# Layer 1's mixer started from its own queries, and a modulation chunk moved from VectorE's feed-forward to TensorE's norm

## The chip, the cores and the metric

The kernel runs as one program on all 8 cores of one Trainium2 chip (two dies of four cores). Each core computes everything it needs for 64 query tokens: four cores the latent sequence of 256 tokens, two cores the context sequence of 128, two repeat such work. Nothing is exchanged between cores; they share the memory's bandwidth. The time is that of the slowest core, in device microseconds (us).

## The reference

The model has two layers of width 1024. Each layer has a mixer and a SwiGLU feed-forward; both are fed by a root-mean-square norm whose result is scaled and shifted by values that a condition vector gives (six chunks of 1024 per layer, the "modulation"), and both are added back through a gate from the same chunks.

```python
def adaln(cond, w, b):                       # per layer: 1024 -> 6 x 1024
    m = jax.nn.silu(cond) @ w + b
    return jnp.split(m, 6, axis=-1)          # shift1, scale1, gate1, shift2, scale2, gate2

# per layer
h = rms_norm(x, norm1_g[l]) * (1.0 + sc1) + sh1
out = mixer(h)                               # layer 0: HGRN2 + mLSTM; layer 1: windowed GQA + latent attention
x = x + g1 * out
h = rms_norm(x, norm2_g[l]) * (1.0 + sc2) + sh2
x = x + g2 * swiglu(h, ffn_w1[l], ffn_w3[l], ffn_w2[l])

# layer 1's projections of h, columns of one w_in: 
qc, kc, vc, cq, ckv, kr = split_cols(h @ w_in, (512, 128, 128, 384, 256, 32))
```

In layer 1, qc and cq are needed for a core's own 64 tokens alone; kc, vc, ckv and kr for all tokens. cq and ckv are normed again and projected (w_uq, w_uk, w_uv) to the heads of the latent attention. The last chunk of layer 1, g2, is needed only at the very end, for the gate of the last feed-forward.

## The kernel before, in words

**Tiles.** Activations of all tokens lie as features by tokens: X is 8 tiles of 128 x 256, float32. A product with all tokens is done as three float32r matmuls of a high and a low part (h_hi, h_lo by w_hi, w_lo): the helpers `three`, `features` and `first_features`, lines 605 to 607. ScalarE (ACT) writes a weight's high part (line 1380), and GpSimd (POOL) and VectorE (DVE) share its low part in pieces of 128 x 512 (line 592, `vector_share` says how many VectorE takes). There are two homes (`SPLIT`) for the parts of a weight unit, so a unit is split when the unit two before it has been used. Products for a core's own 64 tokens (`wide`, line 647) take the float32 weights as they are loaded, with no split.

**Weights.** `plan_units` lists all weight units, of up to 1 MiB, in the order in which SyncE (SP) loads them. SP walks this list, waits for each unit's buffer and issues the load (line 1333). Six buffers `raw0` to `raw5` are used in turn; a raw buffer is free when its unit's low parts have been made (or, without a split, when PE has used it). Further places are `far0` to `far3`, `part` and `late0` to `late6`, which lie over memory of earlier phases. What waits in SP's list holds up every load behind it.

**Modulation.** 48 units of two 128-row pieces of `ada_w` give the twelve chunks. PE does 28 of them early (`strips`, line 730, eight matmuls with 32 columns each, two records apiece in the trace). The last 20, five chunks, are "vada" units: ACT's queue loads them into three places `vada_raw`, VectorE multiplies and adds them up (lines 1975 to 1981) beside layer 0's feed-forward, 16 in the up projections and four in the down projections, and PE sums the partial sums over partitions with ones (`vada_total`, line 748). `far1` lies over the third of these places and receives in1 5, the columns of w_in for cq: SP waits there for the count of all 20.

**Around the change.** Layer 0's down projections run in four pairs of output tiles, each of three weight units and 132 matmuls (`DOWN0_ROWS`). VectorE adds each tile to X and gathers its squares (`residual`, lines 1934 to 1949). `stat(2)` sums the squares on PE (line 787), ACT makes the scale (lines 1395, 1398), and VectorE and ACT make h tile by tile (lines 1880, 1410, 1873). PE then starts layer 1 with ckv and kc over all tokens, then kr, vc, cq and qc; the core's own queries (`queries` into XQ, `query_norm` into hq) are made by VectorE after all tiles of h. Transposes back and forth, rotations, norms and the keys (`nope`) follow, then the scores (line 1122). The last stage, `query_ffn`, streams the last 33 units of 1 MiB through `wide`.

## Time and profile before

| | |
|---|---|
| Time, median of 2 runs | 646.77 us (645.16 to 648.38) |
| Profiled execution | 649.58 us; its slowest core, 6, spans 647.7 us |
| Spans of the cores | 631.2 to 647.7 us |
| PE busy, core 6 | 562.2 us (87%) |
| DVE, ACT, POOL busy | 381.3, 228.5, 252.9 us |
| Moved by DMA | 164.01 MB, mean 253 GB/s |
| Chain that ended last | PE 55%, DMA 18%, DVE 17% |

The profile is one execution on the slowest core; times in it count from the span's start. A busy PE need not be PE at its full rate: the granted clock tells at which share of its full clock it ran, 1.0 for 2.4 GHz and 0.5 for 1.2 GHz, and between them for a mean over both. The idle time of an engine says something only where the chain of waits runs through it.

### The profile page before, as it was taken

The numbers are of one execution on the slowest core, as the hardware profiler recorded it, in microseconds if no ns is written. First come the engines' busy times: TensorE is split into PE (matmuls) and PEld (weight loads), VectorE is DVE, ScalarE is ACT, GpSimd is POOL, SyncE is SP. The second block draws the span as 40 slices with busy tenths as digits, with TensorE's granted clock in tenths as the row PEclk, the third lists the DMA queues.
The fourth block names the chain that finished last, engine by engine and source line by source line (L and its number), as shares of the span: only waits on it lengthen the run. The fifth ranks groups of instructions, "written<-read, shape, count | busy, mean of one in ns | idle before, by whom it ended". The sixth has DMA issues, their size and how long they took to land.

```text
span 647.7 us, 10938 instructions; the slowest of 8 cores (631.2 to 647.7 us)
## 1 busy us (share of the span) xinstructions
PE 562.2 (87%) x4432; PEld 468.4 (72%) x4432; DVE 381.3 (59%) x664; ACT 228.5 (35%) x377; POOL 252.9 (39%) x188
## 2 busy tenths in 40 slices
PE   1568999699999889898999989999496999989982
PEld 0328888598888669698999979998395866456630
DVE  0547698999943868848877875466128843220001
ACT  0016423522356734353443434232234534310200
POOL 0001867839777208444534443765357300000000
PEclk9968999799999999999999979999797999999996
DMA  7989788466639779879999999991999289999990
GB/s 222 315 268 287 243 244 259 126 209 213 229 131 276 245 213 328 258 236 291 312 300 302 326 282 276 286 291 41 296 253 229 83 284 334 312 308 313 325 364 19
DMA packets 102495, 164.01 MB, mean 253 GB/s; under 512 B 5735, under 2 KB 71086, under 8 KB 102190
## 3 DMA queue, kind: packets, MB, share of 16 engines
q1 hardware_dynamic: 91344, 136.78, 67.6%
q10 hardware_dynamic: 11102, 26.54, 13.6%
q8 instruction: 35, 0.57, 0.4%
q14 instruction: 14, 0.11, 0.1%
HBM read 161.70 MB, written 1.61 MB: 252 GB/s over the span
## 4 chain that ended last, share of the span: by engine, by line
PE 55%; DMA 18%; DVE 17%; ACT 3%; issue 3%; POOL 1%; SPq 1%; DVEq 0%; ACTq 0%; POOLq 0%
PE banks L605 10%; PE banks L607 10%; PE banks L606 10%; PE banks L647 8%; DMA raw<-in_ffn_w 7%; DMA raw<-in_ada_w 6%; DMA late<-in_ffn_w 3%; DVE Kd L2178 2%; DVE Qd L2178 2%; PE banks L707 2%; PE banks L723 2%; PE banks L917 2%; PE banks L709 2%; PE banks L708 2%; DMA vada_raw<-in_ada_w 2%
## 5 line engine op out<-in xcount | busy, mean ns | idle before, releaser
L592 POOL TENSOR_TENSOR w<-raw,w 128x512 fp32r<-128x512 f32 x167 | 238.4, 1455 | 262.6 <-ACT w L1380 262.4
L605 PE MATMUL banks<-h_hi,w 128*128 128x256 f32 (+1 forms) x600 | 176.3, 294 | 14.5 <-DVE h_lo L1873 4.9
L606 PE MATMUL banks<-h_lo,w 128*128 128x256 f32 (+1 forms) x600 | 172.3, 287 | 0.0
L607 PE MATMUL banks<-h_hi,w 128*128 128x256 f32 (+1 forms) x600 | 172.2, 287 | 0.0
L1380 ACT ACTIVATE w<-raw 128x2048 fp32r<-128x2048 f32 (+3 forms) x62 | 109.9, 1775 | 104.7 <-PE banks L607 64.5
L605 PEld LDWEIGHTS banks<-h_hi,w 128*128 128x128 f32 (+1 forms) x600 | 117.0, 195 | 21.6 <-issue 14.6
L606 PEld LDWEIGHTS banks<-h_lo,w 128*128 128x128 f32 (+1 forms) x600 | 117.2, 195 | 0.2
L607 PEld LDWEIGHTS banks<-h_hi,w 128*128 128x128 f32 (+1 forms) x600 | 117.0, 195 | 0.2
L592 DVE TENSOR_TENSOR w<-raw,w 128x512 fp32r<-128x512 f32 x62 | 53.6, 899 | 37.0 <-ACT w L1380 36.7
L605 PE MATMUL banks<-u_hi,w 128*128 128x256 f32 x176 | 51.1, 291 | 12.4 <-POOL w L592 9.6
L730 PE MATMUL banks<-raw,cond 128*32 128x256 f32 x448 | 35.6, 445 | 22.3 <-DMA raw<-in_ada_w 22.3
L606 PE MATMUL banks<-u_lo,w 128*128 128x256 f32 x176 | 50.5, 287 | 0.0
L607 PE MATMUL banks<-u_hi,w 128*128 128x256 f32 x176 | 50.5, 287 | 0.0
L605 PEld LDWEIGHTS banks<-u_hi,w 128*128 128x128 f32 x176 | 34.4, 195 | 13.8 <-POOL w L592 9.8
L730 PEld LDWEIGHTS banks<-raw,cond 128*32 128x32 f32 x448 | 13.2, 122 | 36.7 <-DMA raw<-in_ada_w 17.8
L1977 DVE SCALAR_TENSOR_TENSOR banks<-vada_raw,cond,banks 128x1024 f32<-128x1024 f32 x30 | 38.5, 1285 | 0.6
L606 PEld LDWEIGHTS banks<-u_lo,w 128*128 128x128 f32 x176 | 34.4, 195 | 0.0
L607 PEld LDWEIGHTS banks<-u_hi,w 128*128 128x128 f32 x176 | 34.3, 195 | 0.0
L1994 DVE TENSOR_TENSOR uf<-sa,banks 128x256 f32<-128x256 f32 x22 | 9.2, 417 | 34.5 <-issue 29.1
L707 PE MATMUL banks<-w,h_hi 128*128 128x512 f32 x64 | 25.7, 402 | 0.0
L709 PE MATMUL banks<-w,h_lo 128*128 128x512 f32 x64 | 25.0, 391 | 0.0
L708 PE MATMUL banks<-w,h_hi 128*128 128x512 f32 x64 | 25.0, 390 | 0.0
(390 smaller groups left out, 867.4 us busy)
## 6 DMA issues: line engine op xcount, KB each, us to landing
raw<-in_ffn_w SPq DMA_DIRECT2D x39, 1024.0 KB, 16.9
raw<-in_ada_w SPq DMA_DIRECT2D x28, 1024.0 KB, 10.7
vada_raw<-in_ada_w ACTq DMA_DIRECT2D x20, 1024.0 KB, 10.7
raw<-in_w_in_even SPq DMA_DIRECT2D x18, 1024.0 KB, 9.1
late<-in_ffn_w SPq DMA_DIRECT2D x9, 1024.0 KB, 17.0
part<-in_ffn_w SPq DMA_DIRECT2D x8, 1024.0 KB, 18.3
far<-in_ffn_w SPq DMA_DIRECT2D x7, 1024.0 KB, 13.8
raw<-in_w_out_even SPq DMA_DIRECT2D x4, 1024.0 KB, 12.7
```

The costliest lines, as they stand in the source:

```text
L592: eng.tensor_tensor(low_part(s)[:, at:to], whole_raw(u, at, to), high(s)[:, at:to].bitcast(F32), ALU.subtract).then_inc(S[done], 1)
L605: pe.matmul(out, s_hi, m_hi, start=first and j == 0, stop=False)
L606: pe.matmul(out, s_hi, m_lo, start=False, stop=False)
L607: mm = pe.matmul(out, s_lo, m_hi, start=False, stop=last and j == len(terms) - 1)
L647: mm = pe.matmul(wide_out[0][TQ * half:TQ * half + TQ, to:to + cols], x, w[:, k, at:at + cols], start=n < 2, stop=n >= len(terms) - 2, ski ...
L707: pe.matmul(halves_out[c][:, :], h_hi[:, 4 * i + k, t], w1, start=i == 0 and k == 0, stop=False)
L708: pe.matmul(halves_out[c][:, :], h_hi[:, 4 * i + k, t], w2, start=False, stop=False)
L709: mm = pe.matmul(halves_out[c][:, :], h_lo[:, 4 * i + k, t], w1, start=False, stop=i == 1 and k == 3)
L730: mm = pe.matmul(out[32 * g:32 * g + 32, 0:256], cond[:, 2 * i + k, :], w[:, k, 256 * g:256 * g + 256], start=i == 0 and k == 0, stop=i == ...
L1380: act.activation(high(s)[:, 0:n], whole_raw(u), ACT.Copy)\
L1977: ins = dve.scalar_tensor_tensor(so_far[:, :], w, c, so_far[:, :], ALU.mult, ALU.add)
L2178: mul = lambda o, a, b: dve.tensor_tensor(o, a, b, ALU.mult)
```

## The change

The last modulation chunk (layer 1's g2, four units) is no longer summed by VectorE in layer 0's down projections. PE does it with `strips` around `stat(2)`: two of the units are kept in two of the `vada_raw` places (loaded from ACT's queue), two come as ordinary units in SP's list, behind in1 3. So the count of vada units falls from 20 to 16, all in the up projections. In1 5 goes ahead of in1 0 and in1 1 in the list. VectorE makes the queries first, half of XQ after the fourth and eighth residual, and the rest ahead of h; PE starts the mixer with cq and qc, and then ckv; kc, kr and vc follow. VectorE takes two of in1 3's low pieces, ahead of the last residual; POOL leaves in1 2's alone until h is complete; ACT makes in1 2's and in1 4's high parts inside the norm. The list of homes for the last units (`turn_of`) is put in another order, and the cache is loaded two units sooner.

```diff
-ADA_PLACES = {..., "norm1": 2, "ffn0": 20}
+ADA_PLACES = {..., "norm1": 2, "ffn0": 16, "norm2": 4}
...
-    return 4 if name == "in0" and i < 2 else 2 if (name == "up0" and i >= 2) or (name == "out0" and i == 3) else 1 if name == "down0" else 0
+    return 4 if name == "in0" and i < 2 else 2 if (name, i) == ("in1", 3) or (name == "up0" and i >= 2) or (name == "out0" and i == 3) else 1 if name == "down0" else 0
...
-    for k, i in enumerate((0, 1, 5)):
+    for k, i in enumerate((5, 0, 1)):
         add("in1", 1, DT, 256, i)
         down0(6 + k, 7 + k)
     down0(9, 12)
     add("in1", 1, DT, 256, 3)
+    ada("norm2", 2)
     add("in1", 1, DT, 256, 2)
...
-                turn_of = [RAW, in_3, in_2, for_uk, in_4, *range(RAW + 1, first_of_w), first_of_w + later,
+                turn_of = [RAW, last_ada, *range(RAW + 1, first_of_w), in_2, in_4, for_uk, first_of_w + later,
...
+            def kept_modulation(i):
+                n = kept[i]
+                pe.wait_ge(vada_in[i], 16 * ((VADA + 2 - i) // 3 + 1))
+                mm = strips(ada_bank(n), n % 4, vada_raw[:, i, :].rearrange("p (k n) -> p k n", k=2))
+                mark(mm, ("ada", n))
...
+            kept_modulation(0)
             stat(2)
+            kept_modulation(1)
+            modulation("norm2", 2)
...
-            first_features([("ckv", 0), ("ckv", 1), ("kc",)], [(in1(3), 0), (in1(3), P), (in1(2), 0)], 24)
+            wide(("cq",), ...)
+            wide(("qc",), ...)
+            first_features([("ckv", 0), ("ckv", 1)], [(in1(3), 0), (in1(3), P)], 24)
+            dense.was_read(pe, ("cq",))
+            back("cq", (P, TQ), cq_tok)
+            dense.was_read(pe, ("qc",))
+            back("qc", (P, P), qc_tok)
+            features(("kc",), in1(2), 0)
...
             features(("vc",), in1(2), P)
...
+            columns_to(12)
...
+                if units[u][:2] == ("in1", 2):
+                    pool.wait_ge(S["h_ready"], 24 + DT)
...
+                if n == 2:
+                    split_to(split_index[number[("in1", 4)]] + 1)
...
+            norm(2, 24, {3: take_cq, DT - 1: take_qc})
...
+            def query_norm(scale):
+                for g in range(2):
+                    ins = dve.tensor_tensor(hq[:, 4 * g:4 * g + 4, :], by_half[:, g],
+                                            scale.unsqueeze(1).to_broadcast([P, 4, TQ]), ALU.mult)
+                step(ins)
                 for m in range(DT):
+                    dve.tensor_scalar(hq[:, m, :], hq[:, m, :], gain[:, 2, m:m + 1], mod[:, 1, m:m + 1],
+                                      ALU.mult, ALU.add).then_inc(S["hq_ready"], 1)
...
+                    if m == DT - 1:
+                        low_share("in1", 3)
...
                     residual(("down", l, m), 2 * l + 2, l, m, 5)
+                    if m in (4, DT - 1):
+                        queries((by_half[:, m // 5], X[:, m // 5 * 4:m // 5 * 4 + 4, :]))
...
+            dve.wait_ge(S["rstd_ready"], 3)
+            queries((rstd_q[:, :], rstd[:, 0, :]))
+            query_norm(rstd_q[:, :])
             norm(2, 24, None)
+            take_rows(11)
...
             gains(3)
+            biases_to(12)
             dve.wait_ge(S["cache_ready"], 1)
```

SP's list of loads from the end of layer 0's first two down pairs on. `ffn_w2` are down units, `w_in_odd` the columns of layer 1's projections (in1). Before:

```order
L1333 DMA far2<-in_w_in_odd 128x8x128 x2
L1333 DMA raw1<-in_ffn_w2 128x8x256
L1333 DMA far3<-in_w_in_odd 128x8x128 x2
L1333 DMA raw2<-in_ffn_w2 128x8x256
L1333 DMA far1<-in_w_in_odd 128x8x256
L1333 DMA raw3<-in_ffn_w2 128x6x256
L1333 DMA raw4<-in_ffn_w2 128x8x256
L1333 DMA raw5<-in_ffn_w2 128x8x256
L1333 DMA raw0<-in_ffn_w2 128x6x256
L1333 DMA raw1<-in_w_in_odd 128x8x256
L1333 DMA raw2<-in_w_in_odd 128x8x256
L1331 DMA raw3<-in_w_in_odd 128x8x32
```

After:

```order
L1353 DMA far1<-in_w_in_odd 128x8x256
L1353 DMA raw1<-in_ffn_w2 128x8x256
L1353 DMA far2<-in_w_in_odd 128x8x128 x2
L1353 DMA raw2<-in_ffn_w2 128x8x256
L1353 DMA far3<-in_w_in_odd 128x8x128 x2
L1353 DMA raw3<-in_ffn_w2 128x6x256
L1353 DMA raw4<-in_ffn_w2 128x8x256
L1353 DMA raw5<-in_ffn_w2 128x8x256
L1353 DMA raw0<-in_ffn_w2 128x6x256
L1353 DMA raw1<-in_w_in_odd 128x8x256
L1353 DMA raw2<-in_ada_w 128x2x1024
L1353 DMA raw3<-in_ada_w 128x2x1024
```

The 256-column unit into `far1` (in1 5) moves up by four places, and two modulation units come behind in1 3; in1 2, into `raw4`, is the next row.

PE from the last down matmul on; `sq` are the sums of squares, `hq` the core's own queries. Before:

```order
L607 MATMUL banks<-u_hi,w 128x256
L761 MATMUL banks<-const,ada_row 128x128 x2
L787 MATMUL banks<-sq,const 128x256 x2
L605 MATMUL banks<-h_hi,w 128x256
L606 MATMUL banks<-h_lo,w 128x256
L607 MATMUL banks<-h_hi,w 128x256
```

After:

```order
L614 MATMUL banks<-u_hi,w 128x256
L737 MATMUL banks<-vada_raw,cond 32x256 x8
L802 MATMUL banks<-sq,const 128x256 x2
L737 MATMUL banks<-vada_raw,cond 32x256 x8
L737 MATMUL banks<-raw,cond 32x256 x16
L654 MATMUL banks<-far,hq 64x256
L654 MATMUL banks<-raw,hq 64x128
L654 MATMUL banks<-far,hq 64x256
```

Four modulation units (L737; x8 is one) stand around the square sums, and cq (`far` and `raw` by `hq`) is what follows, where the features of all tokens stood.

VectorE from the seventh tile's squares on. Before:

```order
L592 TENSOR_TENSOR w3<-raw0,w1 128x512
L1949 SCALAR_TENSOR_TENSOR X<-banks0,mod,X 128x256
L1936 TENSOR_TENSOR sq<-X 128x256
L1937 TENSOR_TENSOR sq<-sq 128x256
L1949 SCALAR_TENSOR_TENSOR X<-banks1,mod,X 128x256
L1944 TENSOR_TENSOR sq<-X 128x256
L1838 TENSOR_TENSOR mod<-banks2,ada_b_col 128x2x4
L1880 SCALAR_TENSOR_TENSOR ht<-X,gain,rstd 128x256 x2
L1873 SCALAR_TENSOR_TENSOR h_lo<-ht,mod,h_hi 128x256
L1880 SCALAR_TENSOR_TENSOR ht<-X,gain,rstd 128x256
```

After:

```order
L1959 TENSOR_TENSOR sq<-sq 128x256
L599 TENSOR_TENSOR w2<-raw1,w0 128x512 x2
L1971 SCALAR_TENSOR_TENSOR X<-banks1,mod,X 128x256
L1966 TENSOR_TENSOR sq<-X 128x256
L1949 TENSOR_SCALAR XQ<-X,const 128x4x64
L1950 SCALAR_TENSOR_TENSOR XQ<-X,const,XQ 128x4x64 x3
L1949 TENSOR_SCALAR rstd_q<-rstd,const 128x64
L1950 SCALAR_TENSOR_TENSOR rstd_q<-rstd,const,rstd_q 128x64 x3
L1937 TENSOR_TENSOR hq<-XQ,rstd_q 128x256 x2
L1941 TENSOR_SCALAR hq<-hq,gain,mod 128x64 x8
L1906 SCALAR_TENSOR_TENSOR ht<-X,gain,rstd 128x256 x2
L1899 SCALAR_TENSOR_TENSOR h_lo<-ht,mod,h_hi 128x256
```

Between the last squares and the first tile `ht` of h now stand the gathering of the queries and their norm, eighteen operations; two low pieces stand ahead of the last residual.

## Rows read from the trace of the kernel before

**Rows 1.** All cores: span, and mean granted clock of TensorE.

```profile
core 5: 645.9 us, clock 0.954
...
core 6: 647.7 us, clock 0.953
```

**Rows 2.** Stretches of core 6: us, PE, PEld, DVE, ACT, POOL busy, clock, DMA share, GB/s.

```profile
408.85:424.74 15.89, 15.89 (x138) 15.87 (x134) 6.35 (x11) 5.74 (x4) 9.93 (x8) 1.00 0.97 281
...
424.74:442.08 17.34, 16.08 (x135) 15.68 (x132) 11.30 (x14) 5.33 (x3) 11.26 (x9) 1.00 0.72 216
...
442.08:455.18 13.10, 11.61 (x96) 11.43 (x96) 8.39 (x11) 1.91 (x1) 6.23 (x5) 1.00 0.31 77
...
455.18:464.80 9.62, 0.00 (x1) 0.00 (x1) 0.69 (x1) 2.13 (x2) 1.82 (x2) 0.75 1.01 287
...
464.80:471.75 6.95, 6.95 (x40) 6.82 (x44) 2.71 (x4) 2.55 (x2) 5.44 (x4) 0.61 1.04 342
...
488.14:496.06 7.92, 1.59 (x7) 0.62 (x5) 6.08 (x8) 4.13 (x6) 7.92 (x7) 0.88 0.72 156
...
496.06:507.18 11.12, 11.12 (x74) 10.99 (x75) 10.66 (x25) 3.70 (x8) 1.76 (x2) 0.78 0.88 275
...
507.18:530.05 22.87, 22.40 (x166) 18.07 (x163) 12.90 (x36) 11.93 (x37) 5.24 (x4) 1.00 0.45 141
...
571.15:612.28 41.13, 40.69 (x394) 27.17 (x394) 4.79 (x14) 4.66 (x12) 0.00 (x0) 1.00 1.00 319
...
612.28:635.12 22.84, 20.69 (x89) 6.96 (x89) 0.00 (x1) 1.56 (x2) 0.00 (x0) 1.00 0.79 298
```

**Rows 3.** The chain of waits in order of time: start, us, engine, tile.

```profile
449.16 12.23 DMA raw<-in_ffn_w
```

**Rows 4.** Timeline of SP's DMA issues: start, us, line, tiles.

```profile
426.32 2.46 SPq L1333 DMA_DIRECT2D raw<-in_ffn_w  x1
...
448.69 0.37 SPq L1333 DMA_DIRECT2D far<-in_w_in_odd  x1
...
449.16 12.29 SPq L1333 DMA_DIRECT2D raw<-in_ffn_w  x4
```

**Rows 5.** Timeline of VectorE (DVE) around the end of the down phase and the norm.

```profile
447.93 0.74 DVE L1981 SCALAR_TENSOR_TENSOR hq<-vada_raw,cond,banks 128x512 f32<-128x512 f32 x1
...
449.10 0.42 DVE L1936 TENSOR_TENSOR sq<-X 128x256 f32<-128x256 f32 x1
...
450.02 0.69 DVE L592 TENSOR_TENSOR w<-raw,w 128x512 fp32r<-128x512 f32 x1
...
488.99 0.48 DVE L1949 SCALAR_TENSOR_TENSOR X<-banks,mod,X 128x256 f32<-128x256 f32 x1
...
492.19 2.21 DVE L1880 SCALAR_TENSOR_TENSOR ht<-X,gain,rstd 128x256 f32<-128x256 f32 x2 [1.74 <-ACT rstd L1398]
...
498.13 0.48 DVE L1880 SCALAR_TENSOR_TENSOR ht<-X,gain,rstd 128x256 f32<-128x256 f32 x1
...
504.07 0.88 DVE L1928 SCALAR_TENSOR_TENSOR XQ<-X,const,XQ 128x256 f32<-128x256 f32 x2
...
504.87 0.28 DVE L1928 SCALAR_TENSOR_TENSOR rstd_q<-rstd,const,rstd_q 128x64 f32<-128x64 f32 x1
```

**Rows 6.** Stretches of core 5: hole and what follows it.

```profile
455.60:463.60 8.00, 0.02 (x1) 0.00 (x0) 0.69 (x1) 1.48 (x1) 1.80 (x2) 0.82 0.99 294
...
463.61:470.10 6.49, 6.48 (x44) 6.24 (x44) 2.91 (x4) 3.29 (x3) 4.64 (x4) 0.69 1.00 310
```

**Rows 7.** Groups of PE instructions by line, 260 to 300 us: count, busy, mean ns.

```profile
L730 PE MATMUL banks<-raw,cond 128*32 128x256 f32 x32 | 2.1, 385 | 0.0
```

**Rows 8.** Groups of PE instructions by line, 514 to 523.5 us.

```profile
L647 PE MATMUL banks<-far,hq 128*64 128x256 f32 x48 | 7.3, 382 | 0.0
```

**Rows 9.** Timeline of GpSimd (POOL) from 485 us.

```profile
485.96 10.98 POOL L592 TENSOR_TENSOR w<-raw,w 128x512 fp32r<-128x512 f32 x8 [3.06 <-ACT w L1380]
```

**Rows 10.** Timeline of SP's DMA issues, the last stage's late units.

```profile
564.55 2.68 SPq L1333 DMA_DIRECT2D late<-in_ffn_w  x4
```

More of the change, by code:

```diff
@@ L347, in build @@
         by_token = of_x[:, FT * TQ:FT * TQ + 512]
+        of_kn = kn[:].rearrange("p j t -> p (j t)")
+        cq_tok, qc_tok, v_features = (of_kn[:, 2 * P * i:2 * P * i + 2 * P] for i in range(3))
         x_tok, g2_row, y_g, y = (of_hi[:, 512 * i:512 * i + 512] for i in range(4))
@@ L536, in build @@
         first_vada = ada_units("ffn0")[0] // 4
+        kept = list(ada_units("norm2"))[:2]
         vada_at = {n: f for f, n in VADA_AT_UP.items()} | {n: FT + m for m, n in VADA_AT_DOWN.items()}
@@ L543, in build @@
             fetch_at.setdefault(("up", at) if at < FT else ("down", at - FT), []).append(n)
+        for n in range(2):
+            fetch_at.setdefault(("down", n), []).append(VADA + n)
         block = ctx.enter_context(nc.Block())
@@ L654, in wide, with back @@
                         release[u] = (S["half_used"], marks[("unit", u)])
-            def back(key, blocks):
-                turn(misc, ("back", key), [(i * P, by_token[0:rows, i * P:(i + 1) * P]) for i, rows in enumerate(blocks)])
+            def back(key, blocks, src=by_token):
+                turn(misc, ("back", key), [(i * P, src[0:rows, i * P:(i + 1) * P]) for i, rows in enumerate(blocks)])
             def first_features(keys, places, ready, first=0, end=DT):
@@ L1156, in _ @@
             release[in1(4)] = (dense.done, dense.at[("kr",)] + 1)
-            square_sums("ckv_norm", sq, 0)
+            square_sums("cq_norm", cq_sq, 2)
             features(("vc",), in1(2), P)
-            wide(("cq",), [(half, in1(5 + half), k, 0, (2 - half) * P, hq[:, k, :], 0) for k in range(DT) for half in range(2)],
-                 lambda k: pe.wait_ge(S["hq_ready"], k + 1))
-            dense.was_read(pe, ("vc",))
-            turn(misc, ("v",), [(c * P, rt[:, 0, c * P:(c + 1) * P]) for c in range(NCH)])
+            columns_to(12)
             pe.wait_ge(S["odd_in"], 16)
@@ L1168, in _ @@
             rotate(("rot", 0), turn_s, kT[:, 0:T], T)
-            wide(("qc",), [(half, in1(half), k, 0, 2 * P, hq[:, k, :], 0) for k in range(DT) for half in range(2)])
-            dense.was_read(pe, ("cq",))
-            back("cq", (P, TQ))
+            dense.was_read(pe, ("vc",))
+            turn(misc, ("v",), [(c * P, v_features[:, c * P:(c + 1) * P]) for c in range(NCH)])
             misc.was_read(pe, ("rep",))
@@ L1391, in evacuate, with norm @@
                 act.activation(dst, src(bk), func, **kw).then_inc(ring.read(key), 1)
-            def norm(n, base):
+            def norm(n, base, between=None):
                 bk = misc.filled(act, ("stat", n))
@@ L1411, in norm @@
                                    bias=mod[:, l, 8 * k + m:8 * k + m + 1]).then_inc(S["hhi_ready"], 1)
+                    if between is not None and m in between:
+                        between[m]()
             def token_rstd(n):
@@ L1454, in ffn @@
                     fetch_vada(("down", m))
-                split_to(split_index[number[("in1", 4)]] + 1)
             def query_ffn(l):
@@ L1672, in _ @@
             ffn(0)
-            norm(2, 24)
             def take(key, dst):
@@ L1722, in _ @@
                 square(sq[:, k, :], ckvf[:, k, :])
+            split_unit("uv", 1)
+            bk = misc.filled(act, ("back", "cq"))
+            act.activation(cqf[:, 0:3:2, :], bk[:, 0:P].rearrange("p (g t) -> p g t", g=2), ACT.Copy)
+            act.activation(cqf[:, 1, :], bk[:, P:P + TQ], ACT.Copy).then_inc(misc.read(("back", "cq")), 1)
+            misc.was_read(act, ("back", "cq"))
+            for k in range(3):
+                square(cq_sq[:, k, :], cqf[:, k, :])
+            evacuate(misc, ("back", "qc"), two_tiles(qc), two_blocks)
             bk = misc.filled(act, ("cache",))
@@ L1735, in _ @@
             act.activation(mask_r[:, 1, :], cst("mla_mask"), ACT.Copy).then_inc(S["masks_ready"], 1)
-            split_unit("uv", 1)
+            take(("kr",), krr[0:32, :])
+            root("cq_norm", 0, 3 * P)
             for k in range(2):
```

81 lines of the change are left out of this document (31 added, 50 removed).

## The prediction, made before the changed kernel was run

> **What bounds the kernel now.** I read the span of every core first, then the order of time around layer 0's feed-forward, layer 1's norm and the last stage. The slowest cores are 6 and 5 [rows 1]; the profiled execution took 649.58 us for core 6's 647.7 us span, 2.81 us above the median of 646.77, so sums are made on core 6 and scaled by 646.77/649.58 = 0.9957 at the end.
>
> The stretches of core 6 [rows 2] show where PE stands idle late in the program. A pair of down projections without disturbance is the first stretch: 15.89 us, PE busy throughout at the full granted clock of 1.00. Four such pairs would be 63.56 us; from 408.85 to 488.14, where the next stretch of the rows after the down phase begins, they take 79.29. The 15.7 us between are, to within 0.2: 17.34 - 16.08 = 1.26 before the second pair, 13.10 - 11.61 = 1.49 before the third, 9.62 us with nothing on PE from 455.18, 6.95 us for the 36 matmuls behind that hole (a quarter of a pair's 132, so 4.33 us; the granted clock there is 0.61), and 0.57 for the ones-matmuls of the vector engine's last chunk, which end the pieces at 472.24.
>
> What ends the hole is a transfer: in the chain of waits a load of layer 0's down weights takes 12.23 us from 449.16 [rows 3]. Its queue says why it started so late. SP issued a down unit at 426.32 and nothing more until 448.69, when the columns for layer 1's queries (in1 5) went out, and only then the down units behind them [rows 4]. In the code in1 5 waits until VectorE has used all 20 of its modulation units; the last piece of that sum begins at 447.93 and takes 0.74 [rows 5], and in1 5 goes out as it ends. In these 20 us the DMA engines ran dry: 77 GB/s, share 0.31, in the stretch from 442.08 [rows 2]. So **a wait in SP's queue on VectorE, not the weights' bandwidth, makes the hole.** Core 5 has the same hole with 8.00 us, and behind it 6.49 us for the same 36 matmuls and half of the ones-matmuls at a clock of 0.69 [rows 6], where 4.33 + 0.28 would do: 1.88 lost.
>
> **The change, part by part.** (a) The wait. The count drops to 16 and in1 5 goes ahead of the other two. The sixteenth unit is used inside the up projections, before 408.85, so SP finds it done. The down units then depend on bandwidth and on raw buffers, each free once the low pieces six units back are made. From about 409 there are some 16 MiB to bring up to and with in1 2: an estimated 1.5 on the way already, 3 of query columns, 5.5 of down units 6 to 11, 1 of in1 3, 4 of modulation and 1 of in1 2. At the 281 GB/s of the first stretch [rows 2], 3.73 us each, this takes 60 us, to 469. Down unit 8, the first that was late, has 9.25 MiB up to its end (1.5, 3, two modulation units, 2.75 of down units): 443.5, against a split wanted at about 445, one unit before its use in the third pair less the 2.75 us of (b). It is close, but the hole goes: 9.62. With it goes the reduced clock behind it: 6.95 - 4.33 = 2.62.
>
> Here a rule may be weighed. The stretch behind the hole is at 0.61 and the hole itself at 0.75 [rows 2]. The Trainium skill, "TensorE: Matmul & The Clock Gate", section "Terms", puts the penalty at the throttled time times one minus the clock's share; with both stretches counted that would be 10.2 us x 0.5 = 5.1 us, and the sum would fall by 2.5 us more. The row decides: 2.62. (10.2 is from the same rows: a mean of 0.61 over 6.95 us is 5.4 us at the lower level, one of 0.75 over 9.62 is 4.8, and in those 4.8 PE had nothing to run.)
>
> (b) VectorE loses four modulation units in the down phase, so a bank is read in time before pairs two and three: 1.26 + 1.49, and PE loses the 0.57. Nothing else is on PE there. Sum of (a) and (b) on core 6: 9.62 + 2.62 + 1.26 + 1.49 + 0.57 = 15.6; on core 5, with the same stalls: 8.00 + 1.88 + 2.75 + 0.57 = 13.2. Below this lies a hole that half stays (8 us saved); nothing above it, as the pairs are then at PE's pace.
>
> (c) The norm and the mixer, counted from the end of the last down matmul E (488.14 before). Before, the hole to the first feature is 7.92 us, with 1.59 busy, and the scores start at 530.05 [rows 2]: E + 41.9. After:
> - In1 3's two low pieces are new on VectorE ahead of the last residual: 2 x 0.69 [rows 5], so it begins at E + 0.85 + 1.4 = E + 2.25. From there to the norm's first product it was 492.19 - 488.99 = 3.2 [rows 5]: the scale is ready at E + 5.4.
> - PE runs the four moved units: 32 records, two units, took 2.1 us [rows 7], so 1.07 each. One lies before the square sums, where PE idles anyway; three end at about E + 7.4.
> - VectorE gathers half of the queries while PE and ScalarE make the scale: four operations of 0.44 (0.88 for two), hidden. Then the scale's four at 0.28, two products at 0.42 and the first scaled tile: E + 7.6 [rows 5]. So PE starts the queries at E + 7.6, 0.3 us earlier than the features before.
> - The key features' tiles come behind, 0.48 for a product and as much for its low part [rows 5], so the last stands at about E + 17. Cq and qc cover that: 7.3 us [rows 8], to E + 14.9; the two ckv features, 48 matmuls at 0.12, end at E + 20.7.
> - What follows is what was there: 22.87 us [rows 2] less 7.3 for the queries and 0.47 idle, with kc's 24 matmuls (2.9) and the transposes of the last chunk (0.4) added: 18.4, so E + 39.1.
> - Two waits I can see cost about 2 us: VectorE now stands at the last chunk's columns, which PE makes only behind vc, and behind them stand the compressed keys' scale and low parts, for which ScalarE and then PE's values turn wait. Scores at E + 41.1, 0.8 earlier.
>
> POOL leaves in1 2 until the norm is done. Before, its eight pieces took 10.98 us beside the norm, and the norm's first two products 2.21 us where later ones took 0.48 [rows 5, 9]. That slowdown goes, and is in the figures above. Bounds of (c): 2.8 us gained with no waits, 4 us lost if the queries run at the clock of the stretch from 496.06 (0.78, where 72 matmuls took 11.12 us for 8.7) and ScalarE, which takes cq in the middle of the norm, is held up. I take 0.8, nearest to the rows.
>
> (d) The homes. Four output units and the first three of the last feed-forward find a home earlier, so up to 13 us more of transfers are done by the middle of the attention. It buys nothing: late3 and the 19 units behind it in SP's list still wait for the last attention values, at 564.55 [rows 10]. From 571.15 PE is busy 40.69 of 41.13 us, and 20.69 of 22.84 in the down part, idle only for its last transfers [rows 2]; both ends hang on the attention's end and move with it. The two loads that go from ScalarE's queue to SP's I cost at nothing: the same bytes on DMA engines that ran dry here before.
>
> **Sum.** Core 6: 15.6 + 0.8 = 16.4, a span of 631.3. Core 5: 13.2 + 0.8 = 14.0, from 645.9 to 631.9 [rows 1], now the slowest. Plus the 1.9 us around the span (649.58 - 647.7) 633.8, times 0.9957: **631 us**, 2.4% below. About 2% (12.9 us, so 633.8) is what a measurement can tell from no change.
>
> **The rivals.**
> - *The mixer grows (0.20).* PE idles in pieces through the norm, and cq waits for seven short VectorE operations in a row; ScalarE takes cq behind the norm's fourth tile, so a late cq delays all later tiles. For it: the clock of 0.78 behind the same norm before [rows 2]. Against: PE now has 4.3 us more to do there. Price 3 to 6 us: 634 to 637.
> - *The mixer or the clock give more (0.10).* With nothing waiting in (c), 2 us more: 629; if both stretches at the mixed clock cost half of their 10.2 us at the lower level, which the time PE had nothing to run speaks against, 2.5 more: 626.5. That second part is the rule of the page named above.
> - *The change does only half of what it says (0.10).* The loads are late by bandwidth and not by the wait: the first late unit took 12.23 us to land even from an idle queue [rows 3], and down unit 8 has 1.5 us in hand. Half of the hole and of its clock stays: about 636 to 641.
> - *Slower than before (0.03).* One mechanism: ScalarE's high part of in1 2 now stands between the norm's scale and its first tile, and in1 2's load stands behind two modulation loads of 1 MiB in SP's queue, whose buffers come free only with low pieces of late down units. Every microsecond it lands after about E + 6 (479) is a microsecond for all. I have it landing at 469; from 495 on the gain is gone, and at 502 it would be some 653. The idle DMA stretch from 442.08, now usable, speaks against it.
>
> **The numbers.** My case, 631 with its own range of 627.5 to 635, has 0.57. The 80% range reaches from 625 to 640: it takes in the mixer's bounds and most of the half-kept hole. Faster by over 2% means under 633.8: four fifths of my case (0.46), all of the second rival (0.10), a little of the first (0.01): 0.57. Within 2%: 0.40. Slower: 0.03.
>
> **What would show each step.** (a) SP's issues run on after 426 without the 20 us pause, and PE has no idle stretch over 2 us from 408 to the end of the down phase, which then lasts 63.6 to 65 us at a granted clock of 1.00 on every core. (b) No idle before the second and third pair. (c) From the last down matmul to the scores 39 to 43 us; three modulation units between the square sums and cq; VectorE idle at the last chunk's columns. (d) Idle DMA engines before the late units' issue, which still follows the last attention values. The forecast is wrong if the down phase stays over 70 us, if the mixer's stretch leaves 38 to 46 us, or if the last stage, from its first matmul, changes by over 2 us from 64.

## The result and the profile after

The changed kernel takes 637.85 us, the median of 11 runs (634.96 to 643.06), where ten runs of the kernel before have a median of 648.55. The ratio is 0.9853 (95% interval 0.9819 to 0.9888), so the change is 1.5% faster. 631 us was forecast, 2.4% below. The time lies in the predicted 80% range of 625 to 640, but outside the 627.5 to 635 of the main case, and "within 2%" had been given the smaller chance. Medians here and below are over all executions, while ratios and intervals leave out the disturbed ones, so a ratio is not the quotient of two medians.

The profiled execution took 635.14 us. The slowest cores are now 3 and 1, and core 6, the slowest before [rows 1], is among the fast ones:

```profile
core 3: 633.3 us, clock 0.958
...
core 6: 622.6 us, clock 0.971
```

These are stretches of core 3 (us, PE busy, granted clock, DMA share, GB/s): the four pairs of down projections, the norm's hole up to the first query matmul, the queries with ckv, and the rest up to the scores.

```profile
406.74:422.60 15.86, 15.86 (x138) 1.00 0.98 283
422.60:439.46 16.86, 16.23 (x135) 1.00 0.96 287
439.46:456.46 17.00, 16.15 (x134) 1.00 0.87 286
456.46:473.84 17.38, 16.53 (x138) 1.00 0.58 165
473.84:481.25 7.41, 5.09 (x70) 1.00 0.29 85
481.25:494.12 12.87, 12.87 (x112) 1.00 0.97 251
494.12:515.80 21.68, 19.95 (x128) 0.92 1.04 329
```

The hole of [rows 2] is gone, and the granted clock is 1.00 through the whole down phase. But only the first pair runs at the forecast 15.89 us. SP's issues run on (start, us from the first issue to the end of the last, x issues); in1 5 is the `far` row at 401.40:

```profile
401.40 2.40 SPq L1353 DMA_DIRECT2D far<-in_w_in_odd  x1
407.24 0.37 SPq L1353 DMA_DIRECT2D raw<-in_ffn_w  x1
407.66 7.12 SPq L1353 DMA_DIRECT2D far<-in_w_in_odd  x2
414.88 3.88 SPq L1353 DMA_DIRECT2D raw<-in_ffn_w  x1
418.80 10.72 SPq L1353 DMA_DIRECT2D far<-in_w_in_odd  x2
429.62 8.11 SPq L1353 DMA_DIRECT2D raw<-in_ffn_w  x4
```

The pause of some 20 us behind 426.32 in [rows 4] has no counterpart. What PE waits for in the down phase now (total us, times, longest), and below it VectorE's longest wait in the mixer:

```profile
PE banks L612 <- POOL w L599: 2.3, 6, 0.5
```

```profile
DVE mod L1864 <- PE banks L768: 12.9, 1, 12.9
```

The end of the program has not changed. From SP's issue of the first unit that waits for the last attention values to the landing of the last unit, the same 20 units took the same time in the slowest core of both kernels (before, then after: us, granted clock, DMA share, GB/s):

```profile
564.55:633.03 68.48, 1.00 0.94 315
```

```profile
550.29:618.77 68.48, 0.98 0.94 311
```

Each trace has eight cores, so stretches can be averaged. "Down" runs from the first down matmul to the end of the last, "mixer" from there to the first score matmul, "last stage" from the first matmul of the last feed-forward to its last, "rest" from the first down matmul to the end of the core's span. All are us, worked out from the PE records of each core; mean, and in brackets lowest and highest.

| profiled run | first down matmul | down | mixer | last stage | rest |
|---|---|---|---|---|---|
| before | 404.0 (397.6 to 409.3) | 75.7 (73.0 to 79.3) | 41.7 (41.4 to 41.9) | 64.4 (63.9 to 64.9) | 235.3 |
| after | 401.4 (395.6 to 406.7) | 67.1 (67.1 to 67.1) | 40.8 (40.3 to 41.9) | 63.9 (63.1 to 64.8) | 225.5 |
| after_again | 405.1 | 67.1 | 40.7 | 65.0 (63.6 to 66.7) | 226.7 |
| after_third | 405.1 | 67.1 | 41.2 | 65.2 (64.2 to 66.9) | 227.1 |
| wait_alone | 405.1 | 68.1 (67.6 to 70.6) | 42.2 (41.3 to 42.6) | 65.6 | 229.8 |
| half_low | 405.4 | 63.0 (63.0 to 63.0) | 40.6 | 64.8 | 222.1 |
| two_pieces | 406.3 | 67.2 | 40.8 | 64.5 | 226.5 |
| low_late | 404.5 | 67.1 | 39.8 (39.1 to 40.8) | 68.6 (66.8 to 71.4) | 229.1 |
| columns_early | 407.0 | 67.1 | 39.1 (39.1 to 39.2) | 66.8 (63.8 to 69.6) | 226.7 |
| pool_beside | 407.6 | 67.1 | 45.7 (44.6 to 47.4) | 65.6 | 232.0 |
| homes_back | 405.6 | 67.1 | 41.1 | 65.6 (63.8 to 66.8) | 227.6 |
| less_bytes | 404.3 | 67.1 | 40.6 | 61.8 (60.5 to 63.1) | 223.2 |
| best2 | 406.3 | 66.9 | 40.4 | 66.1 | 226.9 |
| best3 | 407.5 | 65.5 | 40.1 | 66.5 | 226.0 |

Before against after, the rest falls by 9.8 us; the ratio of 0.9853 is 9.5 us of 648.55. The first down matmul stands ahead of nearly all that the change moves, and varies by over 10 us between the cores of one execution.

### The profile page after: what moved, and what is told of

Its sections match the earlier page's. It is cut to its first block, busy times and chain, and to the rows that moved or that the text cites. A ratio compares the mean times of both kernels' runs of the same rounds, so it can differ in the third digit from the quotient of the medians.

```text
span 633.3 us, 11041 instructions; the slowest of 8 cores (620.6 to 633.3 us)
## 1 busy us (share of the span) xinstructions
PE 565.1 (89%) x4488; PEld 468.5 (74%) x4488; DVE 374.8 (59%) x651; ACT 228.5 (36%) x377; POOL 250.4 (40%) x186
## 3 DMA queue, kind: packets, MB, share of 16 engines
HBM read 161.70 MB, written 1.61 MB: 258 GB/s over the span
## 4 chain that ended last, share of the span: by engine, by line
PE 62%; DVE 17%; DMA 11%; ACT 3%; POOL 3%; issue 3%; SPq 0%; DVEq 0%; ACTq 0%; POOLq 0%
PE banks L612 12%; PE banks L613 11%; PE banks L614 11%; PE banks L654 9%; DMA late<-in_ffn_w 3%; DMA raw<-in_ada_w 3%; POOL w L599 3%; DMA xtok<-in_x 3%; PE banks L730 2%; DVE Kd L2204 2%; DVE Qd L2204 2%; PE banks L714 2%; PE banks L737 2%; PE banks L932 2%; PE banks L715 2%
## 5 line engine op out<-in xcount | busy, mean ns | idle before, releaser
L613 PEld LDWEIGHTS banks<-h_lo,w 128*128 128x128 f32 (+1 forms) x600 | 115.9, 193 | 0.2
L599 DVE TENSOR_TENSOR w<-raw,w 128x512 fp32r<-128x512 f32 x64 | 56.1, 914 | 28.7 <-ACT w L1402 28.4
L737 PE MATMUL banks<-raw,cond 128*32 128x256 f32 x480 | 38.5, 450 | 22.5 <-DMA raw<-in_ada_w 22.5
L612 PE MATMUL banks<-u_hi,w 128*128 128x256 f32 x176 | 50.3, 286 | 2.3 <-POOL w L599 2.3
L614 PE MATMUL banks<-u_hi,w 128*128 128x256 f32 x176 | 49.4, 281 | 0.0
L737 PEld LDWEIGHTS banks<-raw,cond 128*32 128x32 f32 x480 | 14.3, 122 | 37.8 <-DMA raw<-in_ada_w 18.3
L612 PEld LDWEIGHTS banks<-u_hi,w 128*128 128x128 f32 x176 | 33.1, 188 | 4.1 <-POOL w L599 3.6
L614 PEld LDWEIGHTS banks<-u_hi,w 128*128 128x128 f32 x176 | 33.2, 188 | 0.0
L1999 DVE SCALAR_TENSOR_TENSOR banks<-vada_raw,cond,banks 128x1024 f32<-128x1024 f32 x24 | 30.8, 1285 | 0.4
```

Source lines behind the costliest of these rows:

```text
L599: eng.tensor_tensor(low_part(s)[:, at:to], whole_raw(u, at, to), high(s)[:, at:to].bitcast(F32), ALU.subtract).then_inc(S[done], 1)
L612: pe.matmul(out, s_hi, m_hi, start=first and j == 0, stop=False)
L613: pe.matmul(out, s_hi, m_lo, start=False, stop=False)
L614: mm = pe.matmul(out, s_lo, m_hi, start=False, stop=last and j == len(terms) - 1)
L737: mm = pe.matmul(out[32 * g:32 * g + 32, 0:256], cond[:, 2 * i + k, :], w[:, k, 256 * g:256 * g + 256], start=i == 0 and k == 0, stop=i == ...
L1999: ins = dve.scalar_tensor_tensor(so_far[:, :], w, c, so_far[:, :], ALU.mult, ALU.add)
```

## The experiments

**wait_alone.** From the kernel before: in1 5 behind the down units, nothing else.

```diff
-    for k, i in enumerate((0, 1, 5)):
+    for k, i in enumerate((0, 1)):
         add("in1", 1, DT, 256, i)
         down0(6 + k, 7 + k)
-    down0(9, 12)
+    down0(8, 12)
+    add("in1", 1, DT, 256, 5)
```

> The kernel before with one edit: the columns for layer 1's queries (in1 5), which wait for VectorE's 20 modulation units, stand in SP's list behind down units 8 to 11 and not ahead of them. Everything else of the change is absent. Theory (SP's queue wait makes the hole): no idle stretch of over 2 us is left in the third pair of down projections, the two bank waits of 1.26 and 1.50 us and the 0.57 us of ones-matmuls stay, so the down phase takes 67 to 70 us on every core instead of 73.0 to 79.3, the mixer stays at 41.4 to 41.9, and the time falls by 5 to 9 us from some 648. Rival (the loads are late by bandwidth): the third pair keeps 4 us or more of idle time, and the time stays within 2 us of the kernel before.

Measured: 642.51 us, 0.9835 (0.9804 to 0.9866) of the kernel before in the same runs. That is 1.65% or 10.8 us, as much as the whole change within the intervals, and more than the 5 to 9 us expected. Pairs of core 4:

```profile
410.43:427.80 17.37, 16.11 (x138) 1.00 1.00 289
427.80:445.15 17.35, 15.86 (x132) 1.00 0.98 288
445.15:461.52 16.37, 16.37 (x141) 1.00 0.95 274
461.52:478.02 16.50, 16.14 (x138) 1.00 0.79 215
```

SP issued in1 5 at 450.27, after the down units, and nobody missed it. The hole in the third pair is gone on every core, while the two bank waits (1.26 and 1.49 us, the ends of the first two rows) stay. So the wait in SP's queue made the hole. The bandwidth rival keeps a small remainder: on four cores ScalarE waits for a down unit to land, and on two of these the down phase takes 68.4 and 70.6 us, where the other six cores take 67.6. On core 3, the longer one, the wait ahead of the third pair grows to 2.99 us, and the pair runs at a granted clock of 0.90. The mixer takes 41.3 to 42.6 us, a little over the 41.4 to 41.9 expected.

The mean rest is 229.8, 5.5 us below that of the kernel before, so the traces account for only half of the 10.8 us; no trace of the kernel before was taken beside this run, and the other half stays open. It is 2.7 to 4.3 us over the changed kernel's three traces, too little for the times to tell.

**half_low.** POOL's low pieces of the down units are made for half of their columns, so that part of the computation is left out.

```diff
+                if units[u][0] == "down0" and done == "lo_ready":
+                    to = (at + to) // 2
                 eng.tensor_tensor(low_part(s)[:, at:to], ...
```

> The changed kernel with POOL's low pieces of the down units made for half of their columns only (the other half keeps what lay there, so this part of the computation is left out); every piece and every signal stays. Theory (POOL's pieces of 1.5 us are what paces PE at the start of pairs two to four, the 3.6 us that the prediction lacked): the waits for POOL go and the down phase falls from 67.1 to 63.6 to 64.5 us. Rival (a bank that VectorE reads late is next in line): waits of 0.5 us or more at the first matmul of a pair, down phase 65 to 66.5 us.

Measured: one run of 635.63 us. Pairs of core 3:

```profile
411.74:427.60 15.86, 15.86 (x138) 1.00 1.00 293
427.60:443.30 15.70, 15.70 (x135) 1.00 0.87 244
443.30:458.92 15.62, 15.62 (x134) 1.00 1.03 338
458.92:474.69 15.77, 15.77 (x138) 1.00 0.72 217
```

The down phase takes 63.0 us on every core, with no idle time on PE. POOL's pieces pace PE in the changed kernel: their price is 4.1 us, together with what they cost VectorE beside them, and no bank is late behind them. The 2.3 us listed above as waits for POOL are only the idle part. From start to start, pairs two to four took 16.86, 17.00 and 17.38 us there and take 15.70, 15.62 and 15.77 here.

**two_pieces.** The first unit of each pair: two low pieces on VectorE, two on POOL (before one and three).

```diff
-    ... else 1 if name == "down0" else 0
+    ... else (2 if i % 3 == 0 else 1) if name == "down0" else 0
```

> The changed kernel with one edit: VectorE makes two low pieces instead of one of the first unit of every pair of down projections, POOL two instead of three. In the changed kernel the down phase takes 67.1 us on every core, 3.6 over four undisturbed pairs, with waits of 0.4 to 0.5 us for POOL's pieces six and twelve matmuls into pairs two to four. Theory (POOL's pieces of 1.5 us pace PE there, since a unit's home comes free only 4.2 us before its use): the waits at the twelfth matmul go, 0.6 us of pace each, and most of those at the sixth stay: the down phase takes 65 to 66.2 us, the time falls by 1 to 2 us against the changed kernel's 637.9. Rival (VectorE's own work is what slows the pieces, and a second piece of it ahead of the residual delays the banks): the down phase stays at 67 or grows to 68.5 us with waits for banks.

Measured: 643.29 us, 0.9839 (0.9793 to 0.9885); down phase 67.2. What PE waits for from 399 to 467 in core 3:

```profile
PE banks L612 <- issue: 1.8, 3, 0.7
PE banks L612 <- DVE w L599: 1.4, 1, 1.4
```

POOL is gone from the list, and as much waiting has come back on VectorE's side. Three waits stand ahead of pairs two to four, at the place of the bank waits of the kernel before. The trace names no releaser for them ("issue"), but the residual that frees the bank ends at 432.08, behind two low pieces, and PE starts the third pair at 432.18. The fourth wait is for VectorE's own piece behind the four query operations. The rival is right: POOL's pieces and VectorE's work are two sides of one budget here.

**low_late.** VectorE's pieces of in1 3 behind the query norm.

```diff
-                    if m == DT - 1:
-                        low_share("in1", 3)
...
             query_norm(rstd_q[:, :])
+            low_share("in1", 3)
             norm(2, 24, None)
```

> The changed kernel with one edit: VectorE's two low pieces of in1 3 stand behind the query norm and no longer ahead of the last residual. Theory (the 1.3 us of these pieces lie on the path from the last down matmul to the queries, as the prediction's 1.4 us had it): PE's wait before the last square sums falls from 1.42 to 0.2 us, the first query matmul stands 6.1 us behind the last down matmul instead of 7.4, and the mixer's stretch falls by 1.2 us, from 40.4 to 39.2; the time by about as much. Rival (the modulation strips and the key features set the pace, and what the queries gain is lost again where PE waits for ckv's tiles): the queries start earlier, but the mixer's stretch stays within 0.4 us of 40.4.

Measured: 644.20 us, 0.9852 (0.9812 to 0.9891). The mixer is 1.2 us shorter (39.2 for 40.4, 40.7 for 41.9 where the clock falls in it), as the theory has it, and the last stage in the mean 3.6 us longer than in after_again. In time the run can't be told from the changed kernel. Neither the prediction nor the expectation foresaw the longer last stage. The home that uq, a weight of the latent attention, takes in SP's list comes free only with these pieces. The first row is SP's waits in core 1 from 455 to 500, the second its issue of uq; the last is the time between the last down matmul and 474 (DMA share 0.03, 11 GB/s):

```profile
SPq L1312 <- DVE w L599: 18.7, 3, 11.9
```

```profile
475.02 1.60 SPq L1353 DMA_DIRECT2D raw<-in_mla_w_uq  x2
```

```profile
466.10:474.00 7.90, 1.00 0.03 11
```

Uq goes out 8.9 us behind the last down matmul instead of 2.2, and the loads behind it go out some 4.5 us later. On core 1 the transfers that should have been done at the attention's last values landed 7.4 us behind them, and the 20 units took 75.1 us. It is the mistake that the change repairs, made once more at another place of the same queue.

**columns_early.** PE makes the last chunk's columns behind qc's transposes.

```diff
             back("qc", (P, P), qc_tok)
+            columns_to(12)
             features(("kc",), in1(2), 0)
...
             features(("vc",), in1(2), P)
-            columns_to(12)
```

> The changed kernel with one edit: PE makes the last modulation chunk's columns behind the transposes of qc, some 11 us sooner, and no longer behind vc. Theory (VectorE's 12.9 us of idle time at these columns hold back the compressed keys' scale and low parts, and so PE's two waits of 0.88 and 0.40 us behind them): VectorE's wait falls to under 5 us, both PE waits go, the mixer's stretch falls by 1.2 to 1.7 us from 40.4, and the granted clock of cores that show a lower level there (41.9 us) stays at 1.00. Rival (these PE waits come from ScalarE's order, which takes the keys' high parts and the repeated key late): VectorE's wait shrinks, but the mixer's stretch stays within 0.4 us.

Measured: 640.33 us, 0.9783 (0.9735 to 0.9831). Two of VectorE's waits in core 2's mixer:

```profile
DVE ckv_lo L2399 <- PE banks L1123: 4.0, 1, 4.0
...
DVE mod L1864 <- PE banks L768: 2.4, 1, 2.4
```

PE's two waits of 0.88 and 0.40 us are gone, and the mixer takes 39.1 us on all eight cores, with none at the lower clock there. The theory holds for the mixer. The intervals overlap the changed kernel's, so a gain in time isn't shown: the last stage was 1.6 to 2.9 us longer than in the changed kernel's traces.

**pool_beside.** POOL's wait for the whole norm is taken out.

```diff
-                if units[u][:2] == ("in1", 2):
-                    pool.wait_ge(S["h_ready"], 24 + DT)
```

> The changed kernel without POOL's wait for the whole norm: in1 2's four low pieces run beside VectorE's tiles. Theory (as predicted: POOL and VectorE slow one another): VectorE's tiles of h and of the queries take up to twice their 0.48 us while POOL's pieces run, POOL's piece takes 1.4 us or more, and the first query matmul or the last ckv matmul moves out by 0.5 to 2 us: mixer 41 to 42.5. Rival (PE's queries and strips cover that now): the mixer stays at 40.4 within 0.3.

Measured: 647.36 us, 0.9916 (0.9886 to 0.9946). The operation that suffers is the last step of the queries; the changed kernel's row first, then this one's (x operations, busy us, mean ns):

```profile
L1941 DVE TENSOR_SCALAR hq<-hq,gain,mod 128x64 f32<-128x64 f32 x8 | 1.9, 308 | 0.0
```

```profile
L1939 DVE TENSOR_SCALAR hq<-hq,gain,mod 128x64 f32<-128x64 f32 x8 | 6.2, 837 | 0.0
```

Eight small operations take 4.3 us more while POOL's pieces run beside them, and what stands behind them starts later. PE then waits for the queries (2.9 us in three places on core 4). Behind that its granted clock falls to the lower level on all eight cores (0.55 from 490.20 to 494.00 on core 4), which it does there in none of the changed kernel's traces. Cores 1, 3 and 6 show a second such stretch at the end of the mixer, and take 46.9 to 47.4 us. Over all cores the mixer takes 44.6 to 47.4 us, above the 41 to 42.5 expected, so the price is that of the slower operations and of the clock together. The wait on POOL is what lets the mixer begin with the queries at no loss.

**homes_back.** The former order of the homes.

```diff
-                turn_of = [RAW, last_ada, *range(RAW + 1, first_of_w), in_2, in_4, for_uk, ...
+                turn_of = [RAW, last_ada, in_2, for_uk, in_4, *range(RAW + 1, first_of_w), ...
```

> The changed kernel with the homes of the last units in the former order (in1 2's, uk's and in1 4's places ahead of the three far places). The prediction held this order to be worth nothing, since 20 units still wait for the last attention values. Theory (as predicted): the first stage's transfers have landed within 3 us of that issue, the 20 units take 68 to 70 us, the time is the changed kernel's within 2 us. Rival (with the front some 8 us shorter the backlog counts): the transfers ahead of the 20 land 5 us or more behind the issue, the last down projections wait for loads, and the time is 3 to 6 us over the changed kernel's.

Measured: 643.38 us, 0.9876 (0.9832 to 0.9919), which is not to be told from the 0.9842 of the changed kernel beside it. In core 3 the first unit of the last feed-forward goes out 27.9 us behind the last down matmul, where it was 14.9 (this run first, then the changed kernel):

```profile
501.60 0.42 SPq L1353 DMA_DIRECT2D raw<-in_ffn_w  x1
```

```profile
488.80 0.47 SPq L1353 DMA_DIRECT2D far<-in_ffn_w  x1
```

Yet the transfers ahead of the 20 landed at most 3.2 us behind the issue, and the last stage is 0.4 to 1.7 us longer than in the changed kernel's three traces. 13 us of earlier issue are worth that at most.

**less_bytes.** The last four units of the last down projections load half of their rows. The products use what lay in the other half before, so this part of the computation is left out.

```diff
-                    pieces_of = [(dst, k_first(I["ffn_w2"][1])[:, 2 * i:2 * i + 2, :])]
+                    pieces_of = ... if i < FT // 2 - 4 else \
+                        [(dst[:, 0:1], k_first(I["ffn_w2"][1])[:, 2 * i:2 * i + 1, :])]
```

> The changed kernel with only the first half of each of the last four units of the last down projections loaded (2 MiB less of the 20; these products use what lay there, so this part of the computation is left out). Theory (the last stage is bound by transfers, PE only nearly so): at 3.4 us for 1 MiB the transfers end 6 to 7 us sooner, PE takes over as the bound at its 61.5 to 62.5 us from the first matmul of the stage to its last, and the time falls by 1.5 to 5 us, most on cores whose down part took 22 us and more. Rival (PE's 62 us bind and the transfers only just keep up): the time falls by under 1 us.

Measured: 637.76 us, 0.9774 (0.9722 to 0.9826). By the ratios that is 4.4 us below the changed kernel beside it (after_again), though the two intervals overlap by a little. The down part of the last stage takes 19.1 us on every core, where it took 20.5 to 23.5 in after_again; in core 0 PE is busy 19.32 of 19.70 us there:

```profile
601.90:621.60 19.70, 19.32 (x89) 1.00 0.58 227
```

So in the changed kernel the transfers, not PE, end the last stage, by 1.4 to 4.4 us. They did so before the change too: by the DMA records the last matmul ends 2.4 to 2.5 us behind the last packet of the loads on every core of both kernels, and 4.8 to 6.7 us behind it here.

**after_again, after_third.** The changed kernel beside the others.

> The changed kernel itself, beside the three that follow. Theory: down phase 67.1 us on every core, mixer 40.4 or 41.9, and the last stage bound by transfers: 20 units of 1 MiB behind the attention's last values take 68 to 70 us from their issue; ratio to the kernel before 0.985. With the wait alone taken out that ratio was 0.9835, so theory and measurement leave 0 to 3 us for all the rest of the change.

> The changed kernel once more, as the measure for the two versions beside it. Theory and rival alike: down phase 67.1 us, mixer 40.4 or 41.9, ratio to the kernel before between 0.982 and 0.988.

Measured: 640.19 us, 0.9842 (0.9793 to 0.9891), and 640.36 us, 0.9807 (0.9780 to 0.9834). The kernel before took 652.23 and 652.20 us beside them. These ratios, with 0.9853, are what the others are held against.

**best2, best3.** Three edits and four.

```diff
+                    if m == 6:
+                        queries((by_half[:, 0], X[:, 0:4, :]))
+                        low_share("in1", 3)
...
-                    if m in (4, DT - 1):
-                        queries((by_half[:, m // 5], X[:, m // 5 * 4:m // 5 * 4 + 4, :]))
+                    if m == DT - 1:
+                        queries((by_half[:, 1], X[:, 4:8, :]))
... and columns_to(12) as in columns_early; best3: the shares of two_pieces too
```

> The changed kernel with three edits that take no work away: the last chunk's columns are made behind qc's transposes; VectorE's first half of the queries stands behind its low pieces of the last down units, and no longer ahead of them; its pieces of in1 3 stand ahead of the last residual but one. Theory: pair four loses the excess that it has over pair three (0.4 us), the mixer falls from 40.4 to 39.1, and in1 4, uk and uq are issued 2 to 4 us sooner, so that the transfers ahead of the last 20 still land within 1 us of those's issue: the time falls by 1.5 to 3 us against the changed kernel. Rival (the transfers bind the end): the 20 units take 70 us and more from an issue that lies 1.7 us earlier, and the time stays within 1 us.

> The version with three edits, and as a fourth two low pieces on VectorE for the first unit of each pair. With that edit alone three pairs took 16.55 us and the fourth 17.54, 67.2 in all, since PE waited 1.4 us in the fourth for a piece that VectorE made behind the queries. Theory (moving the queries frees that): four pairs of 16.55, 66.2 us, 0.5 less than the version with three edits, and as much in time. Rival (VectorE's residuals are late ahead of every pair): a pair keeps 17 us or more and the down phase stays at 66.6 to 67.2.

Measured: 640.12 us, 0.9826 (0.9788 to 0.9864), and 639.62 us, 0.9793 (0.9762 to 0.9824), beside after_third's 0.9807: no gain that these runs can tell. Best2 was expected to gain 1.5 to 3 us and did not. Its mixer loses what the columns give, as the pieces of in1 3 now delay the square sums (a wait of 1.82 us in core 0, 1.42 in the changed kernel), and seven cores show the lower clock for 3.4 us behind that wait. In best3 PE waits for POOL no more, and the fourth pair is free:

```profile
409.15:425.71 16.56, 16.12 (x138) 1.00 0.99 283
425.71:442.27 16.56, 15.88 (x132) 1.00 0.92 270
442.27:458.81 16.54, 15.87 (x132) 1.00 0.95 324
458.81:474.70 15.89, 15.89 (x136) 1.00 0.61 175
```

Its down phase is 65.5 us (66.2 expected), 1.6 shorter than the changed kernel's, yet its last stage is 1.3 us longer than after_third's. The rival stated for best2, that transfers bind the end, fits both, where the 20 units take 69.0 to 72.3 us.

## Why the prediction came out as it did

**(a) The wait, 12.2 us: the mechanism is shown, the size was read off the wrong cores.** Wait_alone removes the hole by the order of SP's list alone. In the changed kernel core 6's third pair takes 17.0 us, for 28.67 before. But 9.62 and 2.62 were core 6's, the longest hole of eight: the holes were 4.5 us on four cores and 7.7 to 9.6 on the others, and third pairs took 22.4 to 28.7, 25.0 in the mean. Less 15.9 for a pair and 0.57 for the ones-matmuls, that is 8.6 and not 12.2 us, 3.6 less. Which cores end last changes from run to run, so the mean was the better number: the rest of the program falls by 9.8 us in the mean, and 9.5 were measured. The fit is not always so close. Beside after_again and after_third the ratios are worth 10.3 and 12.6 us, where the rests are 8.6 and 8.2 us below that of the one trace of the kernel before.

**The rule weighed there.** In every trace without the hole the clock stays at 1.00 behind its place, but for core 3 of wait_alone with its longer wait. Core 6's third pair took 28.67 us before, 12.78 over a pair of 15.89, and the hole, the slow matmuls behind it and the ones-matmuls add up to 9.62 + 2.62 + 0.57 = 12.81. Nothing is left for a further gain from the clock inside the hole, in which PE had nothing to run, so that rival falls. An estimate by the Trainium skill's "TensorE: Matmul & The Clock Gate", section "Terms", throttled time times one minus the clock's share, would have added 2.5 us for it. The trace does not bear that out.

**(b) Banks and ones-matmuls, 3.3 us: this step failed.** The bank waits went, as forecast. But the prediction said that the pairs are then at PE's pace, and put POOL's pace at nothing without a row for it. Four pairs took 67.1 us where 63.6 to 65 were expected: 3.5 over 63.6. The down phase with the wait alone taken out was 67.6 on six of eight cores, so the rest of the change bought 0.5 us there. The bank waits had hidden POOL. The home for a pair's first unit comes free only 4.1 us ahead of the pair (418.46 in core 3, where ScalarE's high part begins). That part takes 1.91 us, and three pieces of POOL behind it end at some 425. PE starts the pair at 422.60 and would want the third piece from 424.0. ScalarE's part, POOL's stretch and VectorE's operations in core 3 (start, us in all, x operations):

```profile
418.46 1.91 ACT L1402 ACTIVATE w<-raw 128x2048 fp32r<-128x2048 f32 x1 [4.19 <-PE banks L614]
```

```profile
420.45 9.05 POOL L599 TENSOR_TENSOR w<-raw,w 128x512 fp32r<-128x512 f32 x6 [3.07 <-ACT w L1402]
```

```profile
421.01 0.48 DVE L1971 SCALAR_TENSOR_TENSOR X<-banks,mod,X 128x256 f32<-128x256 f32 x1
...
424.00 1.39 DVE L1959 TENSOR_TENSOR sq<-sq 128x256 f32<-128x256 f32 x1
...
464.57 0.42 DVE L1959 TENSOR_TENSOR sq<-sq 128x256 f32<-128x256 f32 x1
```

Six pieces take 9.05 us, 1.5 each. In the first of a pair's two output tiles PE needs a new piece every six matmuls, 0.72 us, and so catches up with POOL six and twelve matmuls into a pair. Half_low shows the term: 63.0 without that cost. A row of the kernel before would have told of it. Here are POOL's pieces from 408.85 to 475 in core 6 (busy us, mean ns):

```profile
L592 POOL TENSOR_TENSOR w<-raw,w 128x512 fp32r<-128x512 f32 x26 | 37.7, 1476 | 30.3 <-ACT w L1380 30.1
```

The square sum takes 1.39 us beside POOL and 0.42 at 464.57, when POOL waits; the residual, which reads a bank, takes 0.48 beside POOL. The Trainium skill, "SBUF — State Buffer", section "SBUF: two separate sides", says that GpSimd and those VectorE operations that read two operands from SBUF lock each other out for a whole instruction. The trace agrees for these two. For the queries' last step, which reads one tile and two columns, pool_beside's 837 ns show the slowing and not its kind.

**(c) Norm and mixer, 0.8 us gained: right in the mean.** The mean fell by 0.9, from 41.7 to 40.8, where 41.1 was forecast. On core 3 the queries start 7.4 us behind the last down matmul (forecast 7.6), and ckv ends 20.3 behind it (20.7). VectorE stands 12.9 us at the last chunk's columns, and that costs PE 1.28 us (2 forecast); columns_early shows that wait to be the cause. Six cores take 40.4 us, and two take 41.9 with a stretch at the lower clock. The rival of a growing mixer did not come, yet pool_beside shows its place and a price of 4 to 7 us.

One gain in this step comes from the clock. The queries and ckv run at a granted clock of 1.00 (the row from 481.25), where the features before ran at 0.78 [rows 2]. In wait_alone, whose core 4 has PE busy for 1.61 of the first 7.98 us behind the down phase, the matmuls behind that run at 0.72. In the changed kernel PE is busy for 5.09 of 7.41 us there with the moved modulation units. This fits the work that was moved to PE, but no run moves that work alone.

**(d) The homes, nothing: right.** The 20 units wait for the attention's values and take 68.48 us in both kernels; homes_back gives 0.4 to 1.7 us of the last stage at most. The last stage stays within 2 us of 64 in the profiled run; in the two later traces it is 65.0 and 65.2 in the mean, with single cores up to 66.9. What the prediction had not drawn from it: the end is bound by transfers. What an edit saves ahead of the attention is kept only while the earlier transfers land in time, as low_late shows. In best3 they land at most 3.3 us behind the issue of the 20, and why those then take longer stays open.

**The sum.** (a) and (b) were 15.6 us on core 6, and the mean over the cores is 8.6 (75.7 to 67.1). The 7.0 us between are the 3.6 of the cores and the 3.4 to 3.5 of POOL's pace. 637.85 lies in the rival's 636 to 641 for a hole that half stays, but not by that mechanism: no hole stays on any core. That it lies in the 80% range at all is owed to the width of the range and not to the sum. Two things are left open: half of wait_alone's gain, and what moves the first down matmul between 395.6 and 418.2 us, and with it the cores that end last.

## What to carry to other kernels

A queue that issues loads in order is a chain like any engine's: ask of every entry what it waits for and what stands behind it, also when work that frees a home is moved elsewhere. When a stall goes, the next one is found by comparing the producer's pace with the consumer's (1.5 us for a piece against 0.72 for its use), not by the duration of the part that happened to run undisturbed. And size a gain by all cores where its place varies between them; the slowest core of one execution overstated it here.

## What the runs showed of the hardware

Every core of the changed kernel shows 3 to 7 us at the lower level of the clock at the start of the last stage, where only core 7 showed it before, with the same idle times of 1.0, 1.1 and 0.4 us on PE ahead of it. On core 3:

```profile
557.00:565.00 8.00, 8.00 (x62) 0.83 0.97 291
```

The up projections take 42.4 to 44.0 us where seven cores took 41.4, yet the last stage as a whole is no longer (63.9 us in the mean against 64.4), since the transfers end it. In two_pieces, less_bytes, best2 and best3 two or three cores show no such fall, behind the same idle times. Why the clock falls there now, no run here shows.
